# Sample tokens of the feed-forward: from stationary weights to stationary tokens, in one bank per group

## Chip, cores and metric

The kernel runs on the eight cores of one Trainium2 chip. Every core executes the same program on its own share of the data. The metric is the device time of the slowest core in microseconds.

## What is computed

One inference step of two decoder layers, each a mixer (retention in layer 0, sliding-window attention in layer 1) and a SwiGLU feed-forward. There are prompt tokens (2048 on each core) and sample tokens (64 on each core: 16 sequences of 4). The change touches the feed-forward of the sample tokens only:

```python
def swiglu(h, w_in, w_out):
    gu = h @ w_in                       # (tokens, 1024) @ (1024, 2 * 2816)
    g, u = gu[..., :D_FF], gu[..., D_FF:]
    return (jax.nn.silu(g.astype(F32)) * u.astype(F32)).astype(h.dtype) @ w_out

xp = xp + swiglu(rms_norm(xp, norm_ffn[layer]), w_ffn_in[layer], w_ffn_out[layer])
xs = xs + swiglu(rms_norm(xs, norm_ffn[layer]), w_ffn_in[layer], w_ffn_out[layer])
```

## The kernel before

The order of the work on each engine is written out by hand; engines meet through counting semaphores. The normed activations lie transposed in `HT` (model dimension on the partitions, 8 chunks of 128; token columns 0 to 2047 prompt, then 64 sample columns). The residual stream `X` lies token by token.

The hidden dimension, 2816 = 22 units of 128 columns, is cut into six groups, `GROUPS = [4, 4, 4, 4, 3, 3]`; a group's weights `fg` (gate), `fu` (up) and `fo` (out) are loaded in turn by the GpSimd queue into a ring. For each group there are five token steps `si`: four of 512 prompt tokens, and the fifth, `si == 4`, of the 64 sample tokens. For each unit `u` of a step TensorE runs `pe_unit` (L1167 to L1178): eight matmuls for gate into one bank of PSUM and eight for up into the next, each with a 128x128 tile of the weights stationary and the tokens moving. The result is transposed already: hidden dimension on the partitions, tokens in the columns. ScalarE applies SiLU to the gate (`act_unit`, L1183), VectorE multiplies by up and writes the unit's part of `aT` (`dve_unit`, L1198). In the sample step these are matmuls of 64 columns (`n = NS`).

The output product `pe_fout` (L1218) of the step before is laid between the units of the present one, one tile of 128 tokens at a time: behind each unit one, in groups of three two behind the last unit (`outs_at`). VectorE adds its 128x1024 result to `X` (L1231). The sample tokens' output product is issued behind the first unit of the next group; it puts the two halves of the 1024 output columns into the two halves of the partitions of one bank (`pe_pair_out`, L626), so it takes pairs of matmuls with 64 stationary columns. `pe_svg` (L558) in the retention part has that form too, with one stationary tile and two moving ones, and `pe_sotr` (L616) transposes 64 partitions.

In the last group of layer 0 the norms of the next layer are woven in, tile by tile: ScalarE squares a tile (L422), GpSimd makes the scale (L430, L433), ScalarE writes the scaled copy (L439), TensorE transposes it (L449) and VectorE writes it into `HT` (L459).

## Time and profile before

| | us |
|---|---|
| median of 3 runs | 2043.82 (2041.67 to 2045.0) |
| profiled execution, its own time | 2046.97 |
| its span on the slowest core | 2045.3 |
| spans of the eight cores | 2024.3 to 2045.3 |

The span runs from the first to the last instruction of a core; the profiled execution's own time is 1.7 us longer than it. Durations below come from that one execution, on the slowest core, core 4. PE is TensorE, ACT is ScalarE, DVE is VectorE, POOL is GpSimd.

### The profile page before, as it was taken

The page shows a single profiled execution, that of the slowest core. Times are in us where ns is not written, and L with a number is a line of the kernel's source. Part 1 is how long each engine was busy: PE and PEld are TensorE (multiplying, and loading weights), DVE is VectorE, ACT ScalarE, POOL GpSimd, SP SyncE. Part 2 cuts the span into 40 slices and gives each one's busy share as a digit, 9 for nine tenths or more (in the row PEclk, how much of TensorE's full clock was granted, in tenths as well). Part 3 has the DMA queues.
Part 4 walks back from the last instruction along what each step waited for, and adds up shares of the span by engine and source line. Part 5 has one row for each costly group of instructions (what it writes and reads, how often), then busy time and mean ns, then how long its engine had stood idle before and what let it go on. Part 6 is the DMA issues. An engine that isn't in the chain of part 4 may idle for free.

```text
span 2045.3 us, 30979 instructions; the slowest of 8 cores (2024.3 to 2045.3 us)
## 1 busy us (share of the span) xinstructions
PE 1864.5 (91%) x10646; PEld 867.1 (42%) x10850; DVE 1027.7 (50%) x1528; ACT 734.3 (36%) x1201; POOL 345.0 (17%) x543
## 2 busy tenths in 40 slices
PE   5789899998889999999999996899888999999998
PEld 2333344433334444444444443444443444444444
DVE  2456556655556673333433446566662434333444
ACT  3555444554445671111111145566665111111110
POOL 3322222221223320000000013223230000000000
PEclk9999999999999999999999998999998899999999
DMA  8535744655554371453114201200023330330104
GB/s 157 147 58 127 174 104 124 143 138 144 145 155 108 100 171 26 52 104 62 20 28 67 34 9 23 40 1 1 1 40 52 62 62 1 63 48 15 32 9 162
DMA packets 103831, 153.87 MB, mean 75 GB/s; under 512 B 6464, under 2 KB 56640, under 8 KB 103616
## 3 DMA queue, kind: packets, MB, share of 16 engines
q0 software_dynamic: 59920, 59.91, 20.5%
q1 hardware_dynamic: 42672, 89.87, 13.8%
q8 instruction: 91, 1.49, 0.3%
q10 hardware_dynamic: 1088, 2.10, 0.3%
q14 instruction: 60, 0.49, 0.1%
HBM read 167.08 MB, written 48.76 MB: 106 GB/s over the span
## 4 chain that ended last, share of the span: by engine, by line
PE 77%; issue 7%; DVE 7%; DMA 4%; ACT 4%; POOL 1%; DVEq 0%; ACTq 0%; another core or an unknown queue 0%; SPq 0%; POOLq 0%
PE PS L1175 30%; PE PS L1218 14%; PE PS L502 10%; PE PS L479 5%; PE PS L534 3%; PE PS L1407 3%; PE PS L1474 3%; DMA R<-w_ret_in 2%; PE PS L1395 1%; DVE R L979 1%; DMA R<-state 1%; DVE R L1658 1%; DVE R L459 1%; PE PS L601 1%; PE PS L605 1%
## 5 line engine op out<-in xcount | busy, mean ns | idle before, releaser
L1175 PE MATMUL PS<-R 128*128 128x512 bf16 (+1 forms) x3463 | 660.1, 343 | 4.2 <-issue 0.8
L1175 PEld LDWEIGHTS PS<-R 128*128 128x128 bf16 x3520 | 301.9, 98 | 347.1 <-issue 12.5
L1183 ACT ACTIVATE R<-PS 128x512 bf16<-128x512 f32 (+1 forms) x220 | 114.9, 522 | 764.3 <-PE PS L1175 764.2
L1218 PE MATMUL PS<-R 128*128 128x512 bf16 x1362 | 330.6, 382 | 16.6 <-DVE R L459 6.7
L1198 DVE TENSOR_TENSOR R<-R,PS 128x512 bf16<-128x512 bf16 (+1 forms) x220 | 130.4, 593 | 419.7 <-PE PS L1175 385.3
L1231 DVE TENSOR_TENSOR R<-R,PS 128x1024 f32<-128x1024 f32 x192 | 234.5, 1221 | 158.5 <-PE PS L1218 156.5
L502 PE MATMUL PS<-R 128*128 128x512 bf16 x1008 | 242.1, 386 | 4.6 <-DVE R L967 1.8
L1218 PEld LDWEIGHTS PS<-R 128*128 128x128 bf16 x1408 | 134.7, 98 | 171.2 <-issue 21.9
L979 DVE SCALAR_TENSOR_TENSOR R<-R,PS 128x1024 f32<-128x1024 f32 x64 | 78.2, 1221 | 133.2 <-PE PS L605 133.2
L502 PEld LDWEIGHTS PS<-R 128*128 128x128 bf16 x1024 | 94.6, 99 | 118.2 <-issue 28.6
L479 PE MATMUL PS<-R 128*128 128x512 bf16 (+1 forms) x621 | 122.8, 348 | 18.7 <-DVE R L1016 9.2
L534 PE MATMUL PS<-R 128*128 128x512 bf16 x492 | 123.8, 390 | 10.5 <-DVE R L979 4.7
L405 POOL DMA_DIRECT2D R<-w_ffn_in x24 | 21.9, 914 | 465.3 <-PE PS L1175 461.8
L1007 DVE SCALAR_TENSOR_TENSOR R<-R,PS 128x1024 f32<-128x1024 f32 x60 | 72.9, 1215 | 51.2 <-PE PS L692 51.2
L459 DVE TENSOR_TENSOR R<-PS,R 128x1024 bf16<-128x1024 bf16 (+1 forms) x68 | 80.1, 1186 | 33.1 <-PE PS L449 18.1
L738 ACT ACTIVATE R<-PS 128x512 bf16<-128x512 f32 x64 | 38.1, 595 | 161.1 <-PE PS L502 160.7
L1016 DVE TENSOR_TENSOR R<-R,PS 128x512 f32<-128x512 f32 x128 | 84.9, 678 | 18.6 <-PE PS L534 17.7
L479 PEld LDWEIGHTS PS<-R 128*128 128x128 bf16 x640 | 53.3, 99 | 88.2 <-issue 37.4
L449 PE MATMUL PS<-R 128*128 128x128 bf16 (+1 forms) x544 | 43.8, 228 | 49.5 <-ACT R L439 43.5
L439 ACT ACTIVATE R<-R 128x1024 bf16<-128x1024 f32 (+1 forms) x68 | 77.7, 1147 | 26.8 <-POOL R L433 26.7
L534 PEld LDWEIGHTS PS<-R 128*128 128x128 bf16 x512 | 48.2, 100 | 84.0 <-issue 37.4
L864 POOL TENSOR_SCALAR R<-R 128x1 f32<-128x1 f32 x64 | 26.3, 411 | 325.4 <-ACT R L802 325.4
(162 smaller groups left out, 2016.0 us busy)
## 6 DMA issues: line engine op xcount, KB each, us to landing
R<-state SPq DMA_DIRECT2D x64, 512.0 KB, 5.1
ss_out<-R SPq DMA_DIRECT2D x64, 512.0 KB, 3.5
R<-w_ffn_in POOLq DMA_DIRECT2D x16, 1024.0 KB, 11.3
R<-xp SPq DMA_DIRECT2D x16, 512.0 KB, 7.4
R<-w_ret_in POOLq DMA_DIRECT2D x8, 1024.0 KB, 14.4
R<-w_ffn_out POOLq DMA_DIRECT2D x8, 1024.0 KB, 10.8
yp<-R SPq DMA_DIRECT2D x16, 512.0 KB, 2.6
R<-w_ffn_in POOLq DMA_DIRECT2D x8, 768.0 KB, 8.6
```

The source lines that it names most:

```text
L439: q.e.activation(out=self.hb[j % 2][0:n, :], in_=self.X[0:n, t, :], func=AF.Copy, scale=self.nst[0:n, j % 2, 1:2]).then_inc(self.S["act_nc ...
L459: q.e.tensor_tensor(out=self.HT[:, :, t * 128:t * 128 + n], in0=self.psb(self.bank["nt", j])[:, :, 0:n], in1=self.gainT[:, gi, :].unsqueez ...
L479: ins = q.e.matmul(dst, lhsT=w[:, dc, oc * 128:(oc + 1) * 128], rhs=self.HT[:, dc, tok0:tok0 + n], start=dc == 0, stop=dc == 7)
L502: ins = q.e.matmul(self.ps(b), lhsT=self.HT[:, dc, c * 128:(c + 1) * 128], rhs=self.W[name][:, dc, :], start=dc == 0, stop=dc == 7)
L534: ins = q.e.matmul(self.ps(b + hf), lhsT=self.out_in(k)[:, ec, :], rhs=self.W[name][:, ec, hf * 512:(hf + 1) * 512], start=ec == 0, stop=e ...
L979: q.e.scalar_tensor_tensor(out=v, in0=v, scalar=g4[m // NB], in1=self.ps2(b), op0=ALU.mult, op1=ALU.add).then_inc(self.S["dve_s0"], 1)
L1016: q.e.tensor_tensor(out=xv, in0=xv, in1=self.ps(b + hf), op=ALU.add).then_inc(self.S["dve_x"], 1)
L1175: ins = q.e.matmul(self.ps(bb)[:, 0:n], lhsT=w[:, dc, u * 128:(u + 1) * 128], rhs=self.HT[:, dc, tok0:tok0 + n], start=dc == 0, stop=dc == 7)
L1183: q.e.activation(out=self.sgl[i % 2][:, 0:n], in_=self.ps(self.bank["unit", i])[:, 0:n], func=AF.Silu).then_inc(self.S["act_fs"], 1)
L1198: q.e.tensor_tensor(out=self.aT[k % 2][:, u, 0:n], in0=self.sgl[i % 2][:, 0:n], in1=self.ps(self.bank["unit", i] + 1)[:, 0:n], op=ALU.mult ...
L1218: ins = q.e.matmul(self.ps(b + hf), lhsT=a[:, u, tt * 128:(tt + 1) * 128], rhs=w[:, u, hf * 512:(hf + 1) * 512], start=u == 0, stop=u == G ...
L1231: q.e.tensor_tensor(out=xv, in0=xv, in1=self.ps2(b), op=ALU.add).then_inc(self.S["dve_fx"], 1)
```

## The change

The sample step of a group (`si == 4`) is done differently. Instead of one unit after another with the weights stationary, one call `pe_sunit` keeps the 64 sample tokens stationary and moves the weights of all units of the group at once (512 columns, or 384 in a group of three): for each of the eight chunks one matmul for gate into partitions 64 to 127 of a bank and one for up into partitions 0 to 63 of the same bank. ScalarE's SiLU and VectorE's product then work on 64 partitions by 512 (384) columns, and the product `aS` has tokens on the partitions. Behind the first output product, `pe_strans` transposes it in four (three) pieces into the next bank, and ScalarE copies the result into `aT` (`act_strans`). The rest of the step is unchanged. Weights `fg` and `fu` count as used when `pe_sunit` is done, and `UNIT_AT` numbers one unit for a sample step.

```diff
+    def pe_sunit(self, q, l, gi):
...
+        n = GROUPS[gi] * 128
+        self.ht_ready(q, 2 * l + 1, [NT])
+        q.wait_ge(*self.landed(f"fg{l}_{gi}"))
+        q.wait_ge(*self.landed(f"fu{l}_{gi}"))
+        self.claim(q, b)
+        for dc in range(8):
+            gate = q.e.matmul(self.ps(b)[NS:2 * NS, 0:n], lhsT=self.HT[:, dc, SEQ:SEQ + NS], rhs=self.W[f"fg{l}_{gi}"][:, dc, :], start=dc == 0, stop=dc == 7)
+            up = q.e.matmul(self.ps(b)[0:NS, 0:n], lhsT=self.HT[:, dc, SEQ:SEQ + NS], rhs=self.W[f"fu{l}_{gi}"][:, dc, :], start=dc == 0, stop=dc == 7)
...
+    def pe_strans(self, q, l, gi):
+        i = UNIT_AT[l, gi, 4, 0]
+        b = self.bank["unit", i] + 1
+        q.wait_ge("dve_fm", i + 1)
+        self.claim(q, b)
+        for u in range(GROUPS[gi]):
+            ins = q.e.transpose(out=self.psb(b)[:, u, 0:NS], in_=self.aS[0:NS, u * 128:(u + 1) * 128], identity=self.ident[0:NS, 0:NS])
...
+    def act_sunit(self, q, l, gi):
...
+        q.wait_ge("pe_fu", i + 1)
+        q.wait_ge("dve_fm", i - 1)
+        q.e.activation(out=self.sgl[i % 2][0:NS, 0:n], in_=self.ps(self.bank["unit", i])[NS:2 * NS, 0:n], func=AF.Silu).then_inc(self.S["act_fs"], 1)
+
+    def act_strans(self, q, l, gi):
...
+        q.wait_ge("pe_fst", NG * l + gi + 1)
+        q.wait_ge("pe_fo", out_at(l, gi, 2, 3) + 1)
+        q.e.activation(out=self.aT[k % 2][:, 0:G, 0:NS], in_=self.psb(b)[:, 0:G, 0:NS], func=AF.Copy).then_inc(self.S["act_fat"], 1)
+
+    def dve_sunit(self, q, l, gi):
...
+        q.wait_ge("act_fs", i + 1)
+        q.wait_ge("pe_fst", NG * l + gi)
+        q.e.tensor_tensor(out=self.aS[0:NS, 0:n], in0=self.sgl[i % 2][0:NS, 0:n], in1=self.ps(self.bank["unit", i])[0:NS, 0:n], op=ALU.mult).then_inc(self.S["dve_fm"], 1)
...
-        q.wait_ge("dve_fm", UNIT_AT[l, gi, si, G - 1] + 1)
+        if si < 4:
+            q.wait_ge("dve_fm", UNIT_AT[l, gi, si, G - 1] + 1)
+        else:
+            q.wait_ge("act_fat", NG * l + gi + 1)
...
-                    self.pe_unit(q, l, gi, si, u)
+                    if si < 4:
+                        self.pe_unit(q, l, gi, si, u)
+                    elif u < 2:
+                        (self.pe_sunit, self.pe_strans)[u](q, l, gi)
```

**A group of four on TensorE.** TensorE's instructions in the sample step of layer 0's first group, before: units of 64 columns (L1175) alternate with output products (L1218), then comes the next group's first unit and the sample output product (L626).

```order
L1218 MATMUL PS<-R 128x512 x8
L1175 MATMUL PS<-R 128x64 x16
L1218 MATMUL PS<-R 128x512 x8
L1175 MATMUL PS<-R 128x64 x16
L1218 MATMUL PS<-R 128x512 x8
L1175 MATMUL PS<-R 128x64 x16
L1218 MATMUL PS<-R 128x512 x8
L1175 MATMUL PS<-R 128x64 x16
L1218 MATMUL PS<-R 128x512 x8
L1175 MATMUL PS<-R 128x512 x16
L626 MATMUL PS<-R 64x512 x8
```

After, the same place from the last output product ahead of the step on, with the first four matmuls of the new unit, gate (L1192) and up (L1193) in turn:

```order
L1271 MATMUL PS<-R 128x512 x8
L1192 MATMUL PS<-R 64x512
L1193 MATMUL PS<-R 64x512
L1192 MATMUL PS<-R 64x512
L1193 MATMUL PS<-R 64x512
```

and from the last pair of its sixteen matmuls on, with output products (now L1271), transposes (L1205), the next group's first unit (L1177) and the sample output product (L628):

```order
L1192 MATMUL PS<-R 64x512
L1193 MATMUL PS<-R 64x512
L1271 MATMUL PS<-R 128x512 x8
L1205 MATMUL PS<-R 128x64 x4
L1271 MATMUL PS<-R 128x512 x24
L1177 MATMUL PS<-R 128x512 x16
L628 MATMUL PS<-R 64x512 x8
```

Four units between output products have become one long unit ahead of them; the transposes stand behind the first of the four output products, and the other three follow without anything between them.

**The last group of layer 0 on ScalarE.** ScalarE's instructions in the sample step, before, from its first SiLU (L1183) on; L422 and L439 are the two halves of a tile's norm:

```order
L1183 ACTIVATE R<-PS 128x64 [waits pe_fg,dve_fm]
L422 ACTIVATE R<-R 128x1024 [waits dve_fx,pe_nt]
L439 ACTIVATE R<-R 128x1024 [waits pool_nrs]
L422 ACTIVATE R<-R 128x1024 [waits dve_fx,pe_nt]
L439 ACTIVATE R<-R 128x1024 [waits pool_nrs]
L1183 ACTIVATE R<-PS 128x64 [waits pe_fg,dve_fm]
L422 ACTIVATE R<-R 128x1024 [waits dve_fx,pe_nt]
L439 ACTIVATE R<-R 128x1024 [waits pool_nrs]
L1183 ACTIVATE R<-PS 128x64 [waits pe_fg,dve_fm]
L422 ACTIVATE R<-R 128x1024 [waits dve_fx,pe_nt]
L439 ACTIVATE R<-R 128x1024 [waits pool_nrs]
```

After (the norm's lines are now L424 and L441, SiLU of the sample step L1214, the copy behind the transposes L1221):

```order
L1214 ACTIVATE R<-PS 64x384 [waits pe_fu,dve_fm]
L424 ACTIVATE R<-R 128x1024 [waits dve_fx,pe_nt]
L441 ACTIVATE R<-R 128x1024 [waits pool_nrs]
L424 ACTIVATE R<-R 128x1024 [waits dve_fx,pe_nt]
L441 ACTIVATE R<-R 128x1024 [waits pool_nrs]
L1221 ACTIVATE R<-PS 128x3x64 [waits pe_fst,pe_fo]
L424 ACTIVATE R<-R 128x1024 [waits dve_fx,pe_nt]
L441 ACTIVATE R<-R 128x1024 [waits pool_nrs]
L424 ACTIVATE R<-R 128x1024 [waits dve_fx,pe_nt]
L441 ACTIVATE R<-R 128x1024 [waits pool_nrs]
```

Three instructions of 64 columns have become one SiLU of 64x384 ahead of the two norms and one copy behind them; the norms stand in the same order, and SiLU now waits for up as well (`pe_fu`), the last matmul of the unit.

## Rows read from the trace of the kernel before

**Rows 1.** The cores: span, mean granted TensorE clock.

```profile
core 4: 2045.3 us, clock 0.980
```

**Rows 2.** The page: busy time, chain by engine; then groups by line and shape.

```profile
PE 1864.5 (91%) x10646; PEld 867.1 (42%) x10850; DVE 1027.7 (50%) x1528; ACT 734.3 (36%) x1201; POOL 345.0 (17%) x543
...
PE 77%; issue 7%; DVE 7%; DMA 4%; ACT 4%; POOL 1%; DVEq 0%; ACTq 0%; another core or an unknown queue 0%; SPq 0%; POOLq 0%
...
L1175 PE MATMUL PS<-R 128*128 128x512 bf16 x2759 | 632.4, 381 | 4.1 <-issue 0.8 <-DVE R L1702 0.5 <-DVE R L1198 0.2
```

**Rows 3.** Timeline, layer 1, group of four: start, length, engine, line, operation.

```profile
1734.06 0.63 PE L1175 MATMUL PS<-R 128*128 128x64 bf16 x16
...
1736.25 0.63 PE L1175 MATMUL PS<-R 128*128 128x64 bf16 x16
...
1738.44 3.62 PE L1175 MATMUL PS<-R 128*128 128x512 bf16 x16
1741.99 1.05 PE L626 MATMUL PS<-R 128*64 128x512 bf16 x8
1742.98 4.27 PE L1175 MATMUL PS<-R 128*128 128x512 bf16 x19
```

**Rows 4.** Timeline of TensorE, layer 1, a group of three.

```profile
1972.18 2.75 PE L1218 MATMUL PS<-R 128*128 128x512 bf16 x12
1974.77 3.62 PE L1175 MATMUL PS<-R 128*128 128x512 bf16 x16
```

**Rows 5.** Timeline, retention: line 558 and what follows it.

```profile
118.68 1.92 PE L558 MATMUL PS<-R 128*64 128x512 bf16 x16
...
120.43 0.22 PE L574 MATMUL PS<-R 128*64 128x64 bf16 x2
...
120.70 0.59 ACT L764 ACTIVATE R<-PS 64x512 bf16<-64x512 f32 x1 [7.37 <-PE PS L558]
```

**Rows 6.** Timeline of TensorE, retention: transposes of 128 and 64 partitions.

```profile
307.24 0.28 PE L511 MATMUL PS<-R 128*128 128x128 bf16 x2
307.46 0.29 PE L616 MATMUL PS<-R 64*128 64x64 bf16 x4
307.68 0.40 PE L519 MATMUL PS<-R 128*128 128x128 bf16 x4
307.91 0.59 PE L692 MATMUL PS<-R 128*128 128x512 bf16 x2
```

**Rows 7.** Groups by line and shape: VectorE and ScalarE on 64x512.

```profile
L1021 DVE TENSOR_TENSOR R<-R,PS 64x512 f32<-64x512 f32 x34 | 23.2, 683 | 4.4 <-PE PS L626 3.6
...
L764 ACT ACTIVATE R<-PS 64x512 bf16<-64x512 f32 x4 | 2.4, 591 | 9.6 <-PE PS L558 9.6
```

**Rows 8.** Timeline, sample step of layer 0's last group.

```profile
1236.03 0.63 PE L1175 MATMUL PS<-R 128*128 128x64 bf16 x16
...
1236.30 1.22 DVE L1231 TENSOR_TENSOR R<-R,PS 128x1024 f32<-128x1024 f32 x1 [0.57 <-PE PS L1218]
...
1236.58 0.22 ACT L1183 ACTIVATE R<-PS 128x64 bf16<-128x64 f32 x1 [1.52 <-PE PS L1175]
1236.72 1.06 ACT L422 ACTIVATE R<-R 128x1024 bf16<-128x1024 f32 x1
...
1237.89 1.24 PE L1218 MATMUL PS<-R 128*128 128x512 bf16 x5 [0.78 <-DVE R L1231]
...
1243.49 0.20 ACT L1183 ACTIVATE R<-PS 128x64 bf16<-128x64 f32 x1
...
1243.84 0.96 PE L449 MATMUL PS<-R 128*128 128x128 bf16 x8 [2.77 <-ACT R L439]
1243.87 0.22 DVE L1198 TENSOR_TENSOR R<-R,PS 128x64 bf16<-128x64 bf16 x1 [3.41 <-ACT R L1183]
...
1249.26 1.06 ACT L422 ACTIVATE R<-R 128x1024 bf16<-128x1024 f32 x1 [0.87 <-DVE R L1231]
```

**Rows 9.** Window: time, busy time of five engines, granted clock, DMA.

```profile
1200.00:1600.00 400.00, 333.06 (x2450) 168.44 (x2490) 220.39 (x326) 227.09 (x329) 105.96 (x177) 0.95 0.13 20
```

42 lines of the change are left out of this document (32 added, 10 removed).

## Prediction

> **What bounds the kernel now.** I read the page's busy shares and its chain first, then the cores, then the places of the sample step in order of time. TensorE is busy for 91% of the span and carries 77% of the chain that ended last [rows 2]; the slowest core is core 4, at clock 0.980 [rows 1]. In the feed-forward the full 128x512 matmuls of line 1175, 632 us in all, are preceded by only 4.1 us of idle time, what it lists as ending that time is issue and VectorE, no weight transfer [rows 2]. So in the feed-forward whatever TensorE has to do is paid in full, and what ScalarE, VectorE and the transfers do is free unless TensorE comes to wait for it.
>
> The unit of account is the distance between starts. Twelve 128x512 matmuls go from 1972.18 to 1974.77 us, 0.2158 us each [rows 4]. (A few matmul records are missing, so a row may say x7 where the program has 8; starts of the next row are used, and the program's counts.) In a group of four, one sample unit with one output product (16 matmuls of 64 columns, then 8 of 512) repeats after 2.19 us, 1734.06 to 1736.25 [rows 3]. The product takes 8 x 0.2158 = 1.73, so the unit takes 0.465, or 29.1 ns for each matmul of 64 columns. In a group of three a unit is the same 16 matmuls, and only its output product is shorter, 6 x 0.2158 = 1.295. The whole part that is replaced is 22 units in each of two layers, 44 x 0.465 = 20.5 us. That is all that there is to win.
>
> **What is removed and added on TensorE.** Removed: 4 x 0.465 = 1.86 us in each of the eight groups of four, 3 x 0.465 = 1.40 in each of the four groups of three. Added: 16 matmuls with 64 stationary columns in eight pairs that fill the two halves of a bank, and then four (three) transposes.
>
> The pair form is in the trace twice. On line 626, four pairs: the unit ahead starts at 1738.44, its 16 matmuls end their turn at 1741.89, the pairs start at 1741.99 and the next unit at 1742.98 [rows 3]. The 0.99 us hold four turns of 0.2158 = 0.863, so the two matmuls of a pair run together, and 0.10 is lost going in and 0.13 coming out. On line 558, which is exactly the new form (eight pairs, one stationary tile, two moving ones), 118.68 to 120.43 is 1.75 for eight turns of 0.2158 = 1.73 [rows 5]. Group of four: 0.10 + 1.73 + 0.13 = 1.96 against 1.86, **+0.10**. For 384 columns there is no row. Between 64 columns at 29.1 ns and 512 at 215.8 the line has 0.417 ns a column, so a pair takes 0.162 and the unit 0.10 + 1.30 + 0.13 = 1.53 against 1.40, **+0.13**; if such a pair took as long as one of 512 it would be +0.56. The bound below is that neither going in nor coming out costs anything.
>
> At this place the rows can be set against a rule. They show 0.23 us for one excursion into the half-width form. The Trainium skill, TensorEngine Tiling (Array Packing), section Key Properties, says that a change of tiling mode drains the engine; the trace agrees, with those 0.23 us. The same page's section When to Use Tiling advises, for moving operands of at most 64 columns, to swap the two and tile the columns twofold; by it the pass would be halved, which is the third rival below.
>
> The transposes (64 partitions, 128 stationary and 64 moving columns) are of line 616's form. Four full transposes take 307.68 to 307.91, 57 ns each; so the two at 307.24 are through at 307.355, line 616 starts at 307.46, 0.105 later, and the next row comes at 307.68. Of these 0.22, four at 29.1 ns are 0.116 and 0.104 is lost coming out [rows 6]. Together **0.325 for four, 0.30 for three**. The bound below is 0.116, if between matmuls of 512 columns the switch should be hidden. Groups of four: 8 x (0.10 + 0.325) = **+3.4 us**. Groups of three: 0.43 each.
>
> **The new wait.** The transposes need the product of gate and up, which needs the whole unit. From the end of the last pair's turn: ScalarE starts 0.29 later (118.68 + 1.73 = 120.41, then 120.70 [rows 5]), SiLU on 64x512 takes 0.59, as line 764 does [rows 7]; VectorE starts 0.18 after ScalarE's end (1243.69, then 1243.87 [rows 8]) and takes 0.68, as line 1021 on 64x512 [rows 7]; TensorE follows VectorE by 0.15 (the addition at 1236.30 ends at 1237.52; of the six matmuls after it the record of the first is missing, so it started at 1237.89 - 0.22 = 1237.67 [rows 8]). Sum 1.89. What hides it is the one output product between unit and transposes: 0.13 + 1.73 = 1.86, and the transposes' own way in takes 0.10 more. So a group of four waits for nothing; without that product it would wait 1.7. In a group of three the product is shorter, 0.13 + 1.295 = 1.43. For 384 columns I go five sevenths of the way from 64 columns to 512: SiLU from 0.22 to 0.59, 0.49, the product from 0.22 to 0.68, 0.55 [rows 7, 8]: 0.29 + 0.49 + 0.18 + 0.55 + 0.15 = 1.66. Less 1.43 that is 0.23, less the way in, 0.10, it is 0.13; I take 0.15. Behind the waiting transposes on TensorE stand the remaining output products, so it is paid in full. Groups of three outside the place below: 3 x (0.43 + 0.15) = **+1.7 us**.
>
> **Last group of layer 0.** Here the norms of the next layer are woven in and ScalarE sets the pace: TensorE waits 2.77 us for its scaled copy at 1243.84 [rows 8]. ScalarE takes its work in order. Before, the first sample SiLU starts at 1236.58 and the next tile's squares at 1236.72 [rows 8]. After, SiLU needs the whole unit, which TensorE begins at 1236.03: 1236.03 + 0.10 + 1.30 + 0.29 = 1237.72, and with 0.49 for SiLU less the overlap of 0.08 that the two rows show the squares begin at 1238.13, 1.41 late. Two tiles' norms, the output product after them and its addition are all behind it; the next squares, at 1249.26, wait for that addition [rows 8]. So the delay is handed on whole. The small copy after the transposes costs ScalarE about 0.13 more than the SiLU that it replaces, at a place where the addition is awaited anyway: nothing. TensorE's own extra work here (0.43) lies inside the delay. **+1.4 us**.
>
> **Costed at nothing:** fewer and larger instructions on ScalarE and VectorE in the other groups, which have idle time ahead of each; weights set free some 6.6 us earlier (three repeats of 2.19), since nobody waits for weights there; the copy to the transposed buffer, which has at least two output products and a whole unit until it is needed.
>
> **The sum.** 3.4 + 1.7 + 1.4 = 6.5 us. The profiled execution took 2046.97 (span 2045.3 and 1.7 around it), which is 3.1 above the median of 2043.82; it would become 2053.5, and the median **2050.3 us**, 0.32% more. From no change this kernel's measurement can tell about 0.2%, 4.1 us.
>
> **Rivals.**
> 1. *The switches are largely hidden.* All of them free: 12 x (0.23 + 0.21) = 5.3 less, 2045.0. Only those of the transposes: 2.5 less, 2047.8. For it: both rows of that kind stand between short matmuls [rows 6]. Against it: the pair rows stand right between units of 512 columns and show the loss [rows 3]. 17%, no measurable change.
> 2. *More is paid than I count.* Pairs of 384 columns at the price of 512: 4 x 0.43 = 1.7 more, 2052.0, 7%. Pairs that don't run together, against [rows 3, 5]: 8 x 1.73 + 4 x 1.30 = 19 more, 2069, 2%. A less fortunate clock, some 4 more, 2054, 3%.
> 3. *The swap halves the pass,* the other side: the pass of 20.5 us would be 10.3, the transposes take 12 x 0.32 = 3.8 of it back, and with 1.4 at layer 0's end and 0.5 of waits the median is 2043.8 - 10.2 + 5.7 = 2039.3. It decides when a pair of 512 columns takes less than half of its 0.2158; the pair rows show the full turn [rows 3, 5]. 1%.
> 4. *The clock,* the other side too. From 1200 to 1600 us the granted clock is 0.95, that is 40 us at the lower level, 1.2 GHz, with TensorE 333 us busy in 400 [rows 9]: 40 x 0.5 x 0.83 = 16.6 us are lost there. TensorE stands idle in that stretch again and again, as at 1243.84 [rows 8]; if the moved idle times left the clock high, part of that would come back. Faster by over 0.2% would take 6.5 + 4.1 = 10.6 us, 26 of the 40. The idle times themselves stay, hence 4%; in the likeliest such case 2038.
>
> **The numbers.** The forecast has 66%; with rival 2 slower has 78%, no measurable change 17%, faster 5%. The likeliest case's own range is 2048 to 2053. The 8-in-10 range reaches down to the hidden switches, 2045, and up to rival 2 and the clock with the run's own spread, 2057.
>
> **What would show it.** The eight pairs at 1.73 us from first to last turn, with 0.2 around them; four transposes with some 0.1 on either side; no wait of TensorE for the product of gate and up in groups of four and 0.1 to 0.3 in groups of three; squares in layer 0's last group 1.4 later against the step's start; granted clock from 1200 to 1600 again near 0.95. I am wrong if the feed-forward groups keep their length (switches hidden), if the pairs take 3.4 us, if the transposes wait more than 0.3 us, or if the clock of that stretch moves by more than 0.01.

## The result and the profile after

| | before | after |
|---|---|---|
| median | 2043.82 us (3 runs) | 2051.56 us (5 runs, 2050.92 to 2051.88) |
| profiled execution, its own time | 2046.97 | 2051.88 |
| its span on the slowest core | 2045.3 (core 4) | 2050.3 (core 0) |
| mean of its eight spans | 2038.3 | 2043.6 |

The changed kernel is slower: ratio 1.0032, 95% interval 1.0020 to 1.0044. The two medians of the table lie 7.7 us apart (1.0038), inside that interval. The forecast was 0.32% more, 2050.3 us. A second measurement of the same kernel gave 1.0028 (1.0016 to 1.0039). Executions in which one die ran at a visibly lower clock are left out of all figures here.

The page after: busy time, and the chain by engine; then the slowest core; then two groups by line and shape (units of prompt tokens, transposes).

```profile
PE 1890.4 (92%) x10382; PEld 856.3 (42%) x10382; DVE 1029.9 (50%) x1496; ACT 735.0 (36%) x1181; POOL 344.5 (17%) x543
...
PE 78%; DVE 6%; issue 6%; DMA 4%; ACT 4%; POOL 1%; DVEq 0%; ACTq 0%; SPq 0%; POOLq 0%
...
core 0: 2050.3 us, clock 0.978
...
L1177 PE MATMUL PS<-R 128*128 128x512 bf16 x2816 | 636.0, 381 | 0.5 <-DVE R L1764 0.5
...
L1205 PE MATMUL PS<-R 64*128 64x64 bf16 x44 | 3.2, 190 | 0.7 <-DVE R L1228 0.3
```

These rows answer to [rows 1, 2]. The bound is the same, TensorE, with 78% of the chain. Its busy time has grown by 26 us, which isn't what was paid. Core 4 before lacks 204 of its 10850 matmul records (2759 of the prompt units, where core 0 after has all 2816). The six cores before that have all records show 1881.6 to 1884.5 us busy, and after it is 1882.3 to 1890.4. So small differences in such a row, as in its idle time, mean nothing here.

Three words are used from here on. A turn is the time from one matmul's start to the next of the same shape, 0.2158 us for 512 columns. A pair is a gate and an up matmul in the two halves of a bank, which start together and take one turn. An excursion is one stretch of half-width matmuls with the way in and out.

What was paid can be read to 0.01 us from another measure. The sample output product (L626 before, L628 after) starts once in every group. The distance between two such starts is one group with all its steps. It is the same on all eight cores to 0.01 us (one value of one core is 0.03 off), except in layer 0's first and sixth groups and in the attention, where the clock falls to its lower level at times. Worked out from the timelines of all cores, in us:

```
group                              before   after     more
layer 0, first                      75.73    76.15     0.41   (77.42 and 77.83 on cores with 3.4 us at the lower level)
layer 0, second                     85.84    86.60     0.76
layer 0, third and fourth           85.84    86.25     0.41   each
layer 0, fifth (three units)        64.65    65.60     0.95
layer 0, sixth                      81.26    81.98     0.72   cores on which the clock falls alike; mean 82.25, 82.74
attention and entry of layer 1     351.93   351.15            means; 349.6 to 353.3 before
layer 1, first                      52.61    53.02     0.41
layer 1, second to fourth           85.84    86.25     0.41   each
layer 1, fifth (three units)        64.65    65.60     0.95
layer 1, sixth (three units)        61.23    61.93     0.70
```

The differences are taken ahead of rounding. Without the attention that is 7.0 us more. (The mean of the eight spans has grown by 5.3 only; the attention and the stretches ahead of the feed-forward, which the change doesn't touch, came out shorter.) Against the forecast's three terms: eight groups of four 3.65 (3.4 forecast), three groups of three 2.60 (1.7), layer 0's last group 0.72 (1.4). The sum is close because one term was too small and another too large.

**A group of four** in layer 1 on core 0, timeline after (start, length, engine, line, operation), the same step as in [rows 3]:

```profile
1731.70 0.40 PE L1192 MATMUL PS<-R 128*64 128x512 bf16 x1
...
1733.55 1.90 PE L1271 MATMUL PS<-R 128*128 128x512 bf16 x8
1733.80 0.59 ACT L1214 ACTIVATE R<-PS 64x512 bf16<-64x512 f32 x1 [4.73 <-PE PS L1193]
...
1734.57 0.68 DVE L1228 TENSOR_TENSOR R<-R,PS 64x512 bf16<-64x512 bf16 x1 [1.47 <-ACT R L1214]
...
1735.39 0.28 PE L1205 MATMUL PS<-R 64*128 64x64 bf16 x4
...
1735.60 5.36 PE L1271 MATMUL PS<-R 128*128 128x512 bf16 x24
```

The first pair starts 0.09 after the output product ahead of it is through (that one started at 1729.88, and 8 x 0.2158 later is 1731.61). From the first pair to the next product it is 1.85: eight turns of 0.2158 = 1.73 and 0.12 coming out. The transposes start at 1735.39, 0.11 after the product (1733.55 + 1.73 = 1735.28) and are through at 1735.60, 0.21 later. So far each figure is the forecast's. VectorE's product ends at 1735.25, 0.14 before the transposes start: the chain is just hidden, with nothing to spare, since ScalarE starts 0.37 after the last turn and not 0.29.

**A group of three** in layer 1 on core 0, timeline after, the step of [rows 4]:

```profile
1972.88 1.47 PE L1271 MATMUL PS<-R 128*128 128x512 bf16 x6
1973.13 0.49 ACT L1214 ACTIVATE R<-PS 64x384 bf16<-64x384 f32 x1 [5.17 <-PE PS L1193]
1973.79 0.55 DVE L1228 TENSOR_TENSOR R<-R,PS 64x384 bf16<-64x384 bf16 x1 [0.93 <-ACT R L1214]
...
1974.48 0.24 PE L1205 MATMUL PS<-R 64*128 64x64 bf16 x3
...
1974.66 2.76 PE L1271 MATMUL PS<-R 128*128 128x512 bf16 x12
...
1976.23 2.52 DVE L1284 TENSOR_TENSOR R<-R,PS 128x1024 f32<-128x1024 f32 x2 [0.55 <-PE PS L1271]
...
1977.60 1.46 PE L1271 MATMUL PS<-R 128*128 128x512 bf16 x6 [0.18 <-DVE R L1284]
...
1978.89 3.40 PE L1177 MATMUL PS<-R 128*128 128x512 bf16 x15
```

Two waits stand here. The first was forecast: the transposes could start at 1972.88 + 6 x 0.2158 + 0.105 = 1974.28, and start at 1974.48, 0.14 after VectorE's product ends (1973.79 + 0.55). That is 0.20 against 0.15. The second was not. The third output product starts 1.295 after 1974.66, at 1975.96; the fourth could follow at 1977.25 and starts at 1977.60, and its row names the addition, L1284. The fourth product needs the bank of the second one. The second one is through at 1975.96, its addition starts 0.27 later (1976.23), takes 1.22 and is handed back 0.15 later: 1977.60. Products of six matmuls that follow one another every 1.295 don't leave room for that chain of 1.64; the third of three that touch, here the fourth product, must wait out the rest, 0.35. Before, on core 4, the last two products of a group of three also stood without a unit between them, but a unit of 0.465 stood ahead of them, between the second product and the third:

```profile
1971.71 0.63 PE L1175 MATMUL PS<-R 128*128 128x64 bf16 x16
```

The unit at 1971.71 there is what gave VectorE the time. The change took it out of that place and put its work ahead of the first product. Per group: unit 0.12, transposes 0.29, first wait 0.20, second wait 0.35, together 0.96 against the measured 0.95. In the last group of layer 1 the sample tokens' own output product had already been waiting 0.25 for an addition, and after the change it no longer does (it starts 0.09 behind the product ahead of it), so only 0.70 shows. Before, core 4:

```profile
2039.55 0.84 PE L626 MATMUL PS<-R 128*64 128x512 bf16 x6 [0.18 <-DVE R L1231]
```

**Layer 0's last group** on core 0, timeline after; it stands against [rows 8]:

```profile
1233.62 1.46 PE L1271 MATMUL PS<-R 128*128 128x512 bf16 x6 [0.33 <-DVE R L461]
...
1237.07 1.04 ACT L424 ACTIVATE R<-R 128x1024 bf16<-128x1024 f32 x1
...
1241.50 1.23 DVE L461 TENSOR_TENSOR R<-PS,R 128x1024 bf16<-128x1024 bf16 x1 [1.36 <-PE PS L451]
...
1244.17 1.01 PE L451 MATMUL PS<-R 128*128 128x128 bf16 x8 [2.77 <-ACT R L441]
...
1244.97 2.77 PE L1271 MATMUL PS<-R 128*128 128x512 bf16 x6
```

The step starts at 1233.62 + 1.295 = 1234.92. ScalarE's squares start 2.15 after it, before it was 0.69 (1236.03, 1236.72 [rows 8]): 1.46 late, forecast 1.41. The transposes of the second tile, which wait for ScalarE's scaled copy by 2.77 as before, start 9.25 after the step's start and not 7.81: 1.44 late. So far the delay is handed on whole. Then the output product starts 0.80 behind those transposes. Before, it was 1.53. Core 5 of the kernel before has the full rows, and its clock fell to the lower level at nearly the same point of the step as on core 0 after (6.6 us after its start for 6.8 us, against 7.2):

```profile
1235.13 1.01 PE L449 MATMUL PS<-R 128*128 128x128 bf16 x8 [2.77 <-ACT R L439]
1235.16 0.22 DVE L1198 TENSOR_TENSOR R<-R,PS 128x64 bf16<-128x64 bf16 x1 [3.42 <-ACT R L1183]
1235.30 2.35 DVE L459 TENSOR_TENSOR R<-PS,R 128x1024 bf16<-128x1024 bf16 x2
...
1236.66 2.72 PE L1218 MATMUL PS<-R 128*128 128x512 bf16 x6 [0.52 <-DVE R L459]
```

Before, VectorE waited 3.42 us for the SiLU of the second small unit, which ScalarE did behind two norms. With that product still to do (1235.16) it began line 459 for the first of two tiles at 1235.30 only, and the output product needs the bank of that one: it started at 1236.66. After the change there is no small unit there, VectorE has written that tile long before (1241.50 on core 0), and the output product starts as soon as TensorE is free. That gives 0.73 back, which run 10 tests. Against the step's start (1227.32 on core 5) the product stood at 9.34 and now at 10.05, and the next sample output product at 16.50 and now at 17.22: 0.71 and 0.72 more. What is left at the product reaches the group's end.

**Clock.** The window of [rows 9] after:

```profile
1200.00:1600.00 400.00, 339.30 (x2457) 167.45 (x2456) 220.00 (x323) 227.63 (x329) 105.98 (x177) 0.94 0.13 20
```

0.94 against 0.95, each on its own core. By the clock's record in the traces, layer 0's sixth group spends 6.8 or 10.2 us at the lower level (1.2 GHz) on different cores, and the attention 30.7 to 41.0, before and after alike. Both together are 434.18 before and 433.89 after in the mean of eight cores. Where those stretches fall matters too, so the sixth group is compared between cores on which they fall alike. With one stretch of 6.8 us it is 81.27 on three cores before and 81.98 on four after (82.39 on a fifth, where it comes later); with 3.4 and then 6.8 us it is 83.0 and 83.3 on two cores before and 83.8 to 84.0 on three after. The 0.7 stands in both.

### The profile page after: what moved, and what is told of

Read it like the earlier page. It is cut to its first block, busy times and chain, and to the rows that moved or that the text cites. A ratio compares the mean times of both kernels' runs of the same rounds, so it can differ in the third digit from the quotient of the medians.

```text
span 2050.3 us, 30072 instructions; the slowest of 8 cores (2037.1 to 2050.3 us)
## 1 busy us (share of the span) xinstructions
PE 1890.4 (92%) x10382; PEld 856.3 (42%) x10382; DVE 1029.9 (50%) x1496; ACT 735.0 (36%) x1181; POOL 344.5 (17%) x543
## 3 DMA queue, kind: packets, MB, share of 16 engines
q8 instruction: 88, 1.44, 0.3%
## 4 chain that ended last, share of the span: by engine, by line
PE 78%; DVE 6%; issue 6%; DMA 4%; ACT 4%; POOL 1%; DVEq 0%; ACTq 0%; SPq 0%; POOLq 0%
PE PS L1177 29%; PE PS L1271 15%; PE PS L504 10%; PE PS L481 6%; PE PS L536 3%; PE PS L1536 3%; PE PS L1469 3%; DMA R<-w_ret_in 2%; DMA R<-w_ret_out 2%; PE PS L1457 1%; DVE R L1720 1%; DVE R L981 1%; PE PS L1192 1%; PE PS L603 1%; DVE R L461 1%
## 5 line engine op out<-in xcount | busy, mean ns | idle before, releaser
L1177 PE MATMUL PS<-R 128*128 128x512 bf16 x2816 | 636.0, 381 | 0.5 <-DVE R L1764 0.5
L1177 PEld LDWEIGHTS PS<-R 128*128 128x128 bf16 x2816 | 274.4, 98 | 336.1 <-issue 10.4
L1233 ACT ACTIVATE R<-PS 128x512 bf16<-128x512 f32 x176 | 105.0, 597 | 695.9 <-PE PS L1177 695.8
L1271 PE MATMUL PS<-R 128*128 128x512 bf16 x1408 | 335.2, 384 | 12.2 <-DVE R L461 5.7
L1248 DVE TENSOR_TENSOR R<-R,PS 128x512 bf16<-128x512 bf16 x176 | 121.0, 688 | 415.5 <-PE PS L1177 386.7
L1284 DVE TENSOR_TENSOR R<-R,PS 128x1024 f32<-128x1024 f32 x192 | 234.4, 1221 | 148.0 <-PE PS L1271 146.6
L504 PE MATMUL PS<-R 128*128 128x512 bf16 x1024 | 242.0, 384 | 3.8 <-DVE R L969 1.8
L1271 PEld LDWEIGHTS PS<-R 128*128 128x128 bf16 x1408 | 135.4, 98 | 180.8 <-issue 28.8
L504 PEld LDWEIGHTS PS<-R 128*128 128x128 bf16 x1024 | 93.9, 98 | 116.8 <-issue 25.7
L481 PE MATMUL PS<-R 128*128 128x512 bf16 (+1 forms) x640 | 126.4, 354 | 16.5 <-DVE R L1018 8.1
L536 PE MATMUL PS<-R 128*128 128x512 bf16 x512 | 128.0, 395 | 9.4 <-DVE R L981 3.4
L740 ACT ACTIVATE R<-PS 128x512 bf16<-128x512 f32 x64 | 38.0, 594 | 166.1 <-PE PS L504 165.7
L481 PEld LDWEIGHTS PS<-R 128*128 128x128 bf16 x640 | 54.6, 101 | 89.2 <-issue 38.9
L441 ACT ACTIVATE R<-R 128x1024 bf16<-128x1024 f32 (+1 forms) x68 | 77.7, 1147 | 26.8 <-POOL R L435 26.6
L536 PEld LDWEIGHTS PS<-R 128*128 128x128 bf16 x512 | 48.1, 100 | 85.2 <-issue 38.8
```

Of the source, the lines that this page charges most:

```text
L441: q.e.activation(out=self.hb[j % 2][0:n, :], in_=self.X[0:n, t, :], func=AF.Copy, scale=self.nst[0:n, j % 2, 1:2]).then_inc(self.S["act_nc ...
L481: ins = q.e.matmul(dst, lhsT=w[:, dc, oc * 128:(oc + 1) * 128], rhs=self.HT[:, dc, tok0:tok0 + n], start=dc == 0, stop=dc == 7)
L504: ins = q.e.matmul(self.ps(b), lhsT=self.HT[:, dc, c * 128:(c + 1) * 128], rhs=self.W[name][:, dc, :], start=dc == 0, stop=dc == 7)
L536: ins = q.e.matmul(self.ps(b + hf), lhsT=self.out_in(k)[:, ec, :], rhs=self.W[name][:, ec, hf * 512:(hf + 1) * 512], start=ec == 0, stop=e ...
L1177: ins = q.e.matmul(self.ps(bb)[:, 0:n], lhsT=w[:, dc, u * 128:(u + 1) * 128], rhs=self.HT[:, dc, tok0:tok0 + n], start=dc == 0, stop=dc == 7)
L1233: q.e.activation(out=self.sgl[i % 2][:, 0:n], in_=self.ps(self.bank["unit", i])[:, 0:n], func=AF.Silu).then_inc(self.S["act_fs"], 1)
```

## The experiments

Two theories to begin with. **One**: switches at the forecast price, and in groups of three waits that come from where the transposes and the units stand. **Two**: something in the new form itself is dearer in groups of three, the pairs of 384 columns for instance, and the losses don't depend on the order. In every experiment the distances between starts decide; the time of a single execution is too coarse (three of the kernel before lie 3.3 us apart).

**1. Transposes one output product later**, in all groups, on TensorE and ScalarE.

```diff
-                    elif u < 2:
-                        (self.pe_sunit, self.pe_strans)[u](q, l, gi)
+                    elif u != 1:
+                        {0: self.pe_sunit, 2: self.pe_strans}.get(u, lambda *a: None)(q, l, gi)
```

> The changed kernel with the transposes and the copy behind them one place later, behind the second output product instead of the first. Measured from one sample output product (line 628) to the next, the changed kernel has 86.25 us in a group of four (86.60 in layer 0's second group), 65.60 in the groups of three in the middle and 61.93 in the last one; the kernel before has 85.84, 64.65, 61.23. Theory one: a group of three pays 0.43 for the excursions into the half-width forms, 0.20 because the transposes wait for the product of gate and up, and 0.35 because the unit of 0.465 that stood between the second and the third output product is gone, so that the fourth product, which starts 1.295 after the third, waits for VectorE to have added the second (0.27 + 1.22 + 0.15 = 1.64 after its end). With the transposes between second and third product the first wait is gone and 0.30 of spacing is back: 65.1 in the middle, about 61.7 in the last group; 86.25 in all groups of four, the second one too. Rival: the fourth product waits because VectorE's 384-column product pushes its additions back in its queue; then only the 0.20 goes and 65.4 stay. Over the whole kernel theory one gives 1.5 to 2 us less than the changed kernel, ratio to the kernel before about 1.0025.

Measured: ratio 1.0018 (1.0003 to 1.0033). Groups of four 86.25 everywhere, layer 0's second among them; fifth groups 65.12; layer 1's last 61.70. The fifth group of layer 1 on core 4, timeline:

```profile
1970.06 2.76 PE L1271 MATMUL PS<-R 128*128 128x512 bf16 x12
...
1972.76 0.26 PE L1205 MATMUL PS<-R 64*128 64x64 bf16 x3
...
1973.01 2.75 PE L1271 MATMUL PS<-R 128*128 128x512 bf16 x12
...
1975.59 2.75 PE L1177 MATMUL PS<-R 128*128 128x512 bf16 x12
```

Here the second product follows the first at once, and the third has the transposes ahead of it. From 1973.01 to 1975.59 are the twelve turns of two products with no wait. A fifth group costs 0.47 more than before and not 0.95. The two waits of 0.55 are gone, and 0.07 is new: the third product starts 0.25 behind the transposes and not 0.18, when the first addition (VectorE from 1971.64, 1.22 long) has ended and been handed back. So the waits belong to the order. VectorE's product of 384 columns still stands ahead of the additions here, so it isn't what made the fourth product wait (that would have left 65.4). Theory one holds, and theory two falls.

**2. Groups of three as before, groups of four as after.**

```diff
-                    if si < 4:
+                    if si < 4 or G == 3:
                         self.pe_unit(q, l, gi, si, u)
```

> The new sample step in the eight groups of four alone; the four groups of three as in the kernel before. Theory one (every group pays for itself): groups of four 86.25 as in the changed kernel, with 0.35 more in layer 0's second group, groups of three exactly as before, 64.65 and 61.23, and layer 0's last group 81.3 to 83.3 as before; in sum 3.7 us more than the kernel before, ratio 1.0018. Rival (what a group loses is given back or added elsewhere): the groups of three differ from 64.65 though nothing in them was changed, or the whole differs from the sum of the groups by more than 1 us.

Measured: ratio 1.0028 (1.0018 to 1.0038). Fifth groups 64.65 and layer 1's last 61.23, as before to 0.01; groups of four 86.25 and layer 0's second 86.60. So nothing of a group's loss leaks into its neighbour. The time itself didn't show the 3.3 us that are saved against the changed kernel: the ratio of 1.0018 expected is the lower end of the interval. Layer 0's sixth group has fallen to 80.98 in the mean, with 3.4 us at the lower level on seven cores, but the attention has risen to 354.46, with 44.4 us at the lower level on those seven. Both together are 435.44, 1.6 more than after. What a small edit does to the time can be hidden by how the lower level falls in the attention.

**3. No transposes at all.** The sample tokens' output product then reads an old `aT`; the sample result is left out. The copy behind the transposes and VectorE's wait for the transposes of the group before are gone too, and the output product waits for VectorE's product instead of the copy.

```diff
-                    elif u < 2:
-                        (self.pe_sunit, self.pe_strans)[u](q, l, gi)
+                    elif u < 1:
+                        self.pe_sunit(q, l, gi)
```

> The changed kernel without transposes and without the copy behind them: the sample output product reads what an earlier step left in its buffer, so the sample tokens' result is left out. Theory one: four transposes cost 0.325 in place, 0.21 of it for going into and out of their form, so a group of four is 85.93 (0.32 less than 86.25; still 0.10 above before); the group of three loses 0.30 and the wait of 0.20, but the missing transposes leave no spacing either, so the fourth product's wait of 0.35 stays: 65.1. Rival (the switches are already paid by the unit's own exit): 86.13 in a group of four, 0.12 less.

Measured: one time, 2050.59. Groups of four 85.92, fifth groups 65.12, last 61.70. The transposes of a group of four cost 0.33 (86.25 - 85.92), forecast 0.325. What is left of the form is +0.09 for a group of four. In a fifth group 0.48 go and 0.47 stay: 0.12 for the unit and 0.35 for the second wait. TensorE in the fifth group of layer 1, core 1:

```profile
1971.61 2.76 PE L1270 MATMUL PS<-R 128*128 128x512 bf16 x12
...
1974.55 2.75 PE L1270 MATMUL PS<-R 128*128 128x512 bf16 x12 [0.18 <-DVE R L1283]
```

The first two products take 2.59 from 1971.61, so the third could start at 1974.20. It starts 0.35 later, behind the first one's addition. All four products touch now, so the third waits and not the fourth. The wait stays without any transposes, so they don't cause it; the missing unit between products does.

**4. Every transpose done twice.**

```diff
-        for u in range(GROUPS[gi]):
+        for u in 2 * list(range(GROUPS[gi])):
```

> The changed kernel with each of the four (three) transposes done twice in a row. Theory one: a transpose inside its form costs 29 ns, so a group of four takes 0.12 more, 86.37, and a group of three 0.09 more. Rival: the 0.21 that four transposes take beyond their turns is a cost of each transpose (80 ns apiece) and not of the switch: 0.33 more, 86.58.

Measured: 2056.09, groups of four 86.37, fifth groups 65.69 (cores 4 and 5 show 0.9 to 1.0 more in four other groups, with 5 to 6 us at the lower level in each). A timeline of TensorE, core 0, layer 1:

```profile
1737.06 0.39 PE L1205 MATMUL PS<-R 64*128 64x64 bf16 x8
1737.39 4.92 PE L1271 MATMUL PS<-R 128*128 128x512 bf16 x22
```

Eight transposes take 0.33 from their start to the product's, four took 0.21: 0.12 for four, some 29 ns each. That is 0.12 of the 0.33; the other 0.21 is paid for switching, for eight as for four.

**5. Gate and up not in pairs**: all eight gate matmuls first, then all eight for up.

```diff
             gate = q.e.matmul(... start=dc == 0, stop=dc == 7)
+        for dc in range(8):
             up = q.e.matmul(... start=dc == 0, stop=dc == 7)
```

> The changed kernel with the eight gate matmuls of a sample unit ahead of the eight up matmuls, instead of in turn; same operands, same halves of the bank. Theory one (the two matmuls of a pair run together only because they stand next to each other and use different halves of the array's columns): the unit takes sixteen turns instead of eight, 1.73 us more in a group of four (87.98) and 1.30 more in a group of three; in sum about 19 us. Rival: matmuls of 64 stationary columns are cheaper by themselves, and the order doesn't matter: 86.25.

Measured: 2063.35, groups of four 87.14, fifth groups 66.25. Timeline of TensorE, core 0, layer 1:

```profile
1724.10 1.27 PE L1192 MATMUL PS<-R 128*64 128x512 bf16 x5
1725.00 0.40 PE L1194 MATMUL PS<-R 128*64 128x512 bf16 x1
1725.21 0.38 PE L1192 MATMUL PS<-R 128*64 128x512 bf16 x1
...
1725.67 1.24 PE L1194 MATMUL PS<-R 128*64 128x512 bf16 x5
1726.84 1.47 PE L1272 MATMUL PS<-R 128*128 128x512 bf16 x6
```

A group of four costs 0.89 more than after, not the 1.73 of "each matmul its own turn" and not nothing. The rows say why: the first up matmul (L1194) starts at 1725.00 with the fifth gate matmul, while the sixth to eighth (the next at 1725.21) haven't started. Four gate matmuls run alone, four in company, four up matmuls alone: twelve turns, four more than eight, 4 x 0.2158 = 0.86. A fifth group costs 0.65 more, four turns of 384 columns (0.163 each). Both theories of this run missed.

**6. Blocks of four**: gate 1 to 4, up 1 to 4, gate 5 to 8, up 5 to 8.

```diff
-        for dc in range(8):
+        for dc in range(4):
             gate = q.e.matmul(...)
+        for dc in range(4):
             up = q.e.matmul(...)
+        for dc in range(4, 8):
...
```

> The changed kernel with a unit's matmuls in the order four gate, four up, four gate, four up, instead of in turn. With all eight gate matmuls ahead of the eight up matmuls the unit took four turns more (0.89 us), and the first up matmul started together with the fifth gate matmul, past three that had not started. Theory one: TensorE starts a matmul for the free half of the array if it is at most the fourth in line behind the one that runs in the other half; then blocks of four cost nothing, 86.25 in a group of four. Rival: any order but the alternating one costs turns in proportion to the length of its blocks: half of 0.89, 86.7.

Measured: 2050.52, groups of four 86.28, fifth groups 65.63, 0.03 more than after, as theory one has it and not the 0.44 of the rival. The first two rows of the unit, core 0:

```profile
1727.69 0.40 PE L1192 MATMUL PS<-R 128*64 128x512 bf16 x1
1727.70 0.40 PE L1194 MATMUL PS<-R 128*64 128x512 bf16 x1
```

The first up matmul starts with the first gate matmul, though three more gate matmuls stand between them in the program. This confirms the reading of run 5: a matmul on the free half starts ahead of three that wait for the other.

**7. The unit in two halves**, the first four chunks ahead of the last output product of the step before (in groups of three ahead of its last two), the rest where it was: one more excursion, no more matmuls.

```diff
-        for dc in range(8):
+        for dc in range(4 * part, 4 * part + 4):
...
+                    if si == 3 and u == G - 1:
+                        self.pe_sunit(q, l, gi, 0)
```

> The changed kernel with the sample unit cut in two: its first eight matmuls (four pairs) ahead of the last output product of the step before, the other eight where they were. It has one more excursion into the half-width form and nothing else. Theory one: 0.23 more in each group, 86.48 in groups of four, 2.8 us in all. Rival: what is lost around the unit has to do with its waits on semaphores and on the bank, not with the form, and the second excursion costs next to nothing, under 0.05.

Measured: groups of four 86.48, fifth groups 65.83, layer 0's second 86.82: 0.23 more in each. (Its own time, 2074.25, was taken with cores 4 and 5 at a granted clock of 0.96 and says nothing of the edit. Layer 1's last group is 62.16 on six cores, and 70.8 and 72.2 on the other two.) Half a unit on core 4:

```profile
1745.45 0.40 PE L1192 MATMUL PS<-R 128*64 128x512 bf16 x1
...
1746.44 1.90 PE L1273 MATMUL PS<-R 128*128 128x512 bf16 x8
```

0.99 for four turns of 0.863, 0.13 of it coming out, as at line 626 [rows 3]. The price of an excursion is 0.23 beside full products too, so of rival 1, hidden switches, the part on the pairs doesn't hold.

**8. VectorE without its second wait** (`pe_fst`). ScalarE has waited for the same transposes ahead of the SiLU that VectorE waits for anyway.

```diff
         q.wait_ge("act_fs", i + 1)
-        q.wait_ge("pe_fst", NG * l + gi)
```

> The changed kernel without VectorE's own wait for the transposes of the group before (they are long done, and VectorE has meanwhile waited for output products that stand behind them on TensorE, so the order is kept). In the changed kernel VectorE starts the product of gate and up 0.17 us after ScalarE's SiLU ends, 0.11 in layer 0's first group, where that wait is not in the program, and 0.52 in the second, on every core. Theory one: both differences come with the second wait, which is an instruction of its own: 0.11 everywhere, the second group 86.25 instead of 86.60 and the middle groups of three 65.54 instead of 65.60. Rival: the 0.52 has to do with that place in VectorE's program and not with the wait: 86.5 to 86.6 stays there.

Measured: 2050.63. Layer 0's second group 86.53, still 0.28 above the other groups of four; fifth groups 65.53; layer 1's last 61.86. So that wait costs 0.07 where the chain is on the path, as theory one had it. Of the 0.35 that layer 0's second group loses it is the same 0.07 and no more, as the rival had it. There VectorE's product starts 0.53 after SiLU ends, on every core. Core 0, after the change:

```profile
921.17 0.59 ACT L1214 ACTIVATE R<-PS 64x512 bf16<-64x512 f32 x1 [4.74 <-PE PS L1193]
...
922.29 0.68 DVE L1228 TENSOR_TENSOR R<-R,PS 64x512 bf16<-64x512 bf16 x1 [1.82 <-ACT R L1214]
...
923.11 0.27 PE L1205 MATMUL PS<-R 64*128 64x64 bf16 x4 [0.29 <-DVE R L1228]
```

SiLU ends at 921.76 and VectorE starts at 922.29; elsewhere it is 0.17 (1733.80 + 0.59, then 1734.57). The transposes wait 0.29 for it by their row. Run 1 hides the delay behind a second product (86.25), which shows that it lies on this chain. By its row VectorE stood idle for 1.82 us ahead of the product. What delays it there no run settled.

**9. The kernel before with the small units of layer 0's last group early**: two units ahead of the first output product and the third behind it, ScalarE's SiLU for the second ahead of the norms.

```diff
+                    last = l == 0 and gi == NG - 1 and si == 4
+                    for v in ({0: (0, 1), 1: (2,)}.get(u, ()) if last else (u,)):
+                        self.pe_unit(q, l, gi, si, v)
```

> The kernel before, changed in one place: in the sample step of layer 0's last group the second small unit stands directly behind the first, on TensorE, ScalarE and VectorE, and the third behind the first output product, with its SiLU between the two norms of that place. In the kernel before VectorE waits for the second small unit's SiLU, which stands behind two norms on ScalarE, and with it the transfer of the next norm's transposes into its place, which the output product needs. Theory one: that is what the changed kernel gave back (its last group of layer 0 takes 0.7 more where 1.4 was forecast), so this kernel's last group is 0.5 to 0.8 shorter than before: 80.6 where before has 81.3. Rival: the 0.7 came from the clock, and here nothing changes. Over the whole kernel at most 0.8 of 2044 us, within the measurement.

Measured: ratio 0.9983 (0.9968 to 0.9997), but the group is 82.59 in the mean against 82.25, where 0.5 to 0.8 less was expected. Core 0, timeline:

```profile
1228.91 1.10 PE L1175 MATMUL PS<-R 128*128 128x64 bf16 x32
...
1230.07 1.06 ACT L422 ACTIVATE R<-R 128x1024 bf16<-128x1024 f32 x1
...
1237.29 1.01 PE L449 MATMUL PS<-R 128*128 128x128 bf16 x8 [2.84 <-ACT R L439]
...
1238.10 2.76 PE L1218 MATMUL PS<-R 128*128 128x512 bf16 x6
```

The output product does start 0.81 after the second tile's transposes, as it should. But the squares start 1.16 after the step and not 0.69, behind another unit and its SiLU, and the transposes 8.38 after the step and not 7.81. 0.72 won, 0.57 given away, 0.15 left. The mean hides it, since the lower level falls otherwise on more cores; where it falls alike the group is 81.16 against 81.27 (one stretch of 6.8 us) and 82.56 against 82.63 (two of 3.4 us, four cores against three), 0.1 less. The mechanism held, the size expected did not. What the ratio shows below 1 isn't found in the group that was edited (the attention, which the edit doesn't touch, was 351.12 in this profile and 351.93 before), so I don't count it as its gain.

**10. The kernel before with one VectorE instruction moved**: the product of the second small unit behind line 459 instead of ahead of it.

```diff
+                    late = l == 0 and gi == NG - 1 and si == 4 and u == 1
+                    if not late:
+                        self.dve_unit(q, l, gi, si, u)
...
+                            if late and t == 10:
+                                self.dve_unit(q, l, gi, si, u)
```

> The kernel before with one instruction of VectorE moved: in the sample step of layer 0's last group the product of the second small unit stands behind the first of the two transfers of norms (line 459) at that place instead of ahead of it. In the kernel before VectorE waits there for that unit's SiLU, which ScalarE runs behind two norms, and both transfers come late; the output product starts 1.53 us after the second tile's transposes. Theory one: it starts 0.81 after them, as in the changed kernel and in the one with the small units early, and since nothing else is moved, the last group of layer 0 is 0.7 shorter at the same clock (80.6 where before has 81.3, 82.3 where it has 83.0). Rival: the time is taken up again by the next wait of ScalarE, and the group stays at 81.3. Over the whole kernel at most 0.7 of 2044 us, ratio 0.9997: within the measurement.

Measured: ratio 0.9993 (0.9984 to 1.0003); the group is 81.88 in the mean, 0.37 less than before, on one core 80.91. Core 4, timeline:

```profile
1235.13 1.23 DVE L459 TENSOR_TENSOR R<-PS,R 128x1024 bf16<-128x1024 bf16 x1 [0.72 <-PE PS L449]
...
1237.79 1.01 PE L449 MATMUL PS<-R 128*128 128x128 bf16 x8 [2.77 <-ACT R L439]
1237.82 0.22 DVE L1198 TENSOR_TENSOR R<-R,PS 128x64 bf16<-128x64 bf16 x1 [1.46 <-ACT R L1183]
...
1238.60 2.77 PE L1218 MATMUL PS<-R 128*128 128x512 bf16 x6
...
1238.91 1.23 DVE L459 TENSOR_TENSOR R<-PS,R 128x1024 bf16<-128x1024 bf16 x1 [0.86 <-PE PS L449]
```

VectorE starts on the awaited tile at 1235.13, the output product starts 0.81 after the transposes and not 1.53, and the tile of 1237.79 is written behind it. So this one instruction of 0.22 us, which stood ahead of another on VectorE and waited 3.4, is what gave 0.73 back in the changed kernel. How much reaches the group's end depends on where the lower level falls. On the one core with a single stretch of 6.8 us the group is 80.91 against 81.27 before, 0.36 less; on the seven with two stretches of 3.4 us it is 82.02 in the mean against 82.63 on three cores before, 0.61 less. On core 4 the loss is between the third small unit (1241.16) and the next product (1243.29), 2.13 where core 5 before has 1.68. The clock is at the lower level in nearly all of both (all of the 2.13, 1.5 of the 1.68), 0.22 stands as "issue" ahead of the product, and what the rest is no run settled. Theory one has the wait right and expected a little too much of the group, 0.7 less. It is the best version found; its time is not distinguishable from before.

**11. The changed kernel again**, beside runs 8 and 10.

> The changed kernel itself, against the kernel before on the same chip as the one with a product moved. Theory one: the groups' sum, 6.3 us outside layer 0's last group and attention, and 0 to 0.7 there: ratio 1.003, within 1.002 to 1.004. Rival: under 1.002, the excursions being partly hidden.

Measured: 2052.03, ratio 1.0028 (1.0016 to 1.0039), as theory one has it. Every distance outside the three places with a varying clock is the first measurement's to 0.01, but for the one value named there.

## Why the prediction was right and where it was wrong

Two steps of the prediction failed. One is the wait put at 0.15 in a group of three, which left out a second wait of 0.35 for a bank. The other is "the delay is handed on whole" in layer 0's last group, where half of it came back. The bound, the sign, the price of the new form and the term of the groups of four held.

**Bound and sign.** TensorE pays for everything that it does in the feed-forward; the replaced part is worth 20.5 us and the new form costs a little more. Right: 1.85 + 0.09 against 1.86 in a group of four, before any transpose.

**Groups of four, +0.425 each.** Right: +0.41 in seven of eight, made up of 0.09 (forecast 0.10) and 0.33 (0.325) by run 3. The Trainium skill, TensorEngine Tiling (Array Packing), section Key Properties, has the engine drain at a change of tiling mode; run 7 puts the price of one excursion at 0.23 and agrees. The eighth, layer 0's second group, pays 0.35 more on the chain forecast as "waits for nothing". That chain had no margin: the hand-off from TensorE to ScalarE took 0.37 where line 558 gave 0.29, so it needed 0.37 + 0.59 + 0.18 + 0.68 + 0.14 = 1.96 for the 1.89 forecast, and the cover is 0.12 + 1.73 + 0.11 = 1.96. Any delay on VectorE is then paid in full.

**Groups of three, 3 x (0.43 + 0.15).** This is the term of the sum that failed, 1.7 for 2.60. The price of the 384-column pair, interpolated at 0.162, was 0.163; unit and transposes came to 0.41 (0.43 forecast). The first wait was 0.20. Missed was the second: the prediction looked at what the transposes wait for and not at what the units had been spacing. The rows for it were there: an addition takes 1.22 and the hand-offs at its ends 0.42, a short product takes 1.295, and each bank is needed again by the next product but one. The removed unit was costed only as work, though it was also the gap between two products. Run 3 shows that the 0.35 stays without transposes, and run 1 that it goes when the transposes fill the gap (all but 0.07). In layer 1's last group 0.25 of it was there before the change already.

**Layer 0's last group, +1.4.** The delay was right at the squares (1.46 for 1.41) and at the next transposes (1.44). "So the delay is handed on whole" was the step that failed: 0.72 is left at the group's end for 1.4 forecast. 0.73 of the delay came back because a small VectorE instruction with a late operand no longer stood ahead of the one that TensorE waits for. Run 10 shows that with this instruction moved alone.

**Costed at nothing.** Right for weights, ScalarE and the copy to the transposed buffer; no row of the groups after, outside layer 0's last one, shows TensorE waiting for a transfer or for ScalarE. For VectorE wrong by the two items above, one of each sign.

**Rivals.** Hidden switches (1): excluded by run 7 for the pairs (0.23 paid) and by run 4 for the transposes (0.21 paid beside their own 0.12). More paid (2): the 384 pairs no; unpaired would have been 8 x 0.89 = 7 in the groups of four and not 14, by run 5. The swap halving the pass (3): each turn is 0.2158 for a pair, no. The Trainium skill, TensorEngine Tiling (Array Packing), section When to Use Tiling, advises the swap for moving operands of at most 64 columns; it did not pay here: the old form already ran at 29.1 ns a matmul, and 16 of those are worth 0.465, as much as 2.2 turns. The clock (4): layer 0's sixth group and the attention sum to 0.3 less in the mean, and the granted clock of the window went from 0.95 to 0.94.

**The whole.** 6.5 forecast, 7.0 by the distances, ratio +0.32% forecast and measured; the median came out 1.3 us above the forecast one. That the ratios agree to 0.01% is in part luck: +0.9 in one term, +0.25 in another and -0.7 in the third, in a measurement whose interval is 0.24% wide.

## What to carry to other kernels

A unit of work that is taken out from between two products is also a gap, in which another engine empties a bank. Before costing its removal as time won, write down for each product which bank it needs, when the reader of that bank ends, and whether the products that now touch leave that long. On an engine that takes its work in the program's order, as VectorE did here, look for a small instruction with a late operand standing ahead of one that the bounding engine waits for. In run 10 moving it cost nothing in any other group and won 0.36 to 0.61 us in its own.

## What was not expected of the hardware

- Matmuls on the two halves of the array need not be neighbours in the program. One on the free half started ahead of three that were waiting for the other half (runs 5 and 6), and in run 5 not while four or more were waiting. The Trainium skill, TensorE: Matmul & The Clock Gate, section The mechanism, has matmuls "pc-monotone in start AND end", that is, starting and ending in the program's order; the trace of run 5 differs, with an up matmul starting at 1725.00 and a gate matmul ahead of it in the program at 1725.21. The measurement decides.
- Going to the half-width form and back cost 0.09 to 0.10 in and 0.12 to 0.13 out in every case seen here: four turns of 512 columns (run 7), eight of 512, eight of 384 (after).
- ScalarE started 0.37 us after the last turn of the new unit's pairs beside 0.29 at line 558, and VectorE once 0.53 after ScalarE, at the same place on every core, beside 0.17. Neither has a cause shown.
